# At most three weight chunks in flight on SyncE's DMA queue

### What does this kernel compute?

```python
def swiglu(h, w_in, w_out):
    gate, up = jnp.split(h @ w_in, 2, axis=-1)
    return (jax.nn.silu(gate) * up) @ w_out
...
    for l in range(DEPTH):                       # DEPTH = 2
        x = x + 0.5 * swiglu(rmsnorm(x, norm_g[l, 0]), ffn_w_in[l, 0], ffn_w_out[l, 0])
        h = rmsnorm(x, norm_g[l, 1])
        x = x + m                                # m: conv heads (layer 0) or pooling (layer 1) of h
        x = x + 0.5 * swiglu(rmsnorm(x, norm_g[l, 2]), ffn_w_in[l, 1], ffn_w_out[l, 1])
    y = rmsnorm(x, final_norm_g)
```

### What does the change do?

SyncE now waits, ahead of chunk c, until chunk c-3 has landed on all sixteen DMA engines. The wait for a free ring slot stays. Sizes, order, ring and slots stay too.

```diff
+IN_FLIGHT = 3
...
+def landings(c):
+    return 16 if is_spare(c) else 16 * (ring_order(c) // RING + 1)
...
             def load(c, src, n):
                 if not is_spare(c) and ring_order(c) >= RING:
                     sp.wait_ge(w_used, ring_chunk(ring_order(c) - RING) + 1)
+                if c >= IN_FLIGHT:
+                    sp.wait_ge(w_landed[slot(c - IN_FLIGHT)], landings(c - IN_FLIGHT))
                 sp.dma_start(w[:, slot(c), 0:n], src).then_inc(w_landed[slot(c)], 16)
...
             def landed(c):
-                pe.wait_ge(w_landed[slot(c)], 16 if is_spare(c) else 16 * (ring_order(c) // RING + 1))
+                pe.wait_ge(w_landed[slot(c)], landings(c))
```

### Where does the old version spend its time?

How to read it: one execution, slowest core, us unless ns; L and a number is a source line. 1 busy time by engine, 2 the same in 40 slices (tenths; PEclk the granted TensorE clock), 3 DMA queues, 4 the chain that set the end, 5 groups by cost and what they waited for, 6 DMA issues and landing times.

```text
span 477.5 us, 5928 instructions; the slowest of 8 cores (474.4 to 477.5 us)
## 1 busy us (share of the span) xinstructions
PE 385.5 (81%) x2248; PEld 179.9 (38%) x2248; DVE 62.7 (13%) x199; ACT 68.4 (14%) x187; POOL 14.7 (3%) x25
## 2 busy tenths in 40 slices
PE   2998999999968899999977777776665796675765
PEld 2822236999953523323321222122211532132212
DVE  1300000110388610000000100000001300000001
ACT  2100001200457231111200201010100111010101
POOL 1000000000055000000000000000000000000000
PEclk9999999999998578888888888899999899799899
DMA  7999999999999999999999999999999999999991
GB/s 219 316 339 345 340 340 330 320 336 338 345 345 338 338 336 330 345 340 343 334 342 340 339 345 340 339 336 333 327 343 346 343 346 342 332 338 334 333 332 50
DMA packets 24739, 156.28 MB, mean 327 GB/s; under 512 B 2764, under 2 KB 3788, under 8 KB 9992
## 3 DMA queue, kind: packets, MB, share of 16 engines
q1 hardware_dynamic: 24712, 155.90, 97.0%
HBM read 154.99 MB, written 0.91 MB: 327 GB/s over the span
## 4 chain that ended last, share of the span: by engine, by line
SPq 50%; DMA 21%; PE 20%; issue 4%; DVE 3%; ACT 2%; DVEq 0%; ACTq 0%
SPq L342 49%; PE psum L675 8%; PE psum L703 8%; DMA w_sb<-early_in 7%; DMA w_sb<-late_in 7%; DMA w_sb<-late_out 7%; ACT hidden_room_sb L530 2%; DVE taps_sum_sb L1006 1%; PE psum L623 1%; PE psum L648 1%; DVE taps_sum_sb L1001 0%; PE psum L772 0%; PE psum L767 0%; PE psum L605 0%; DVE norm_room_sb L911 0%
## 5 line engine op out<-in xcount | busy, mean ns | idle before, releaser
L703 PE MATMUL psum<-w_sb,norm_room_sb 128*64 128x512 f32 (+2 forms) x640 | 155.7, 628 | 35.3 <-DMA w_sb<-late_in 28.2
L703 PEld LDWEIGHTS psum<-w_sb,norm_room_sb 128*64 128x64 f32 x640 | 50.2, 151 | 131.9 <-issue 127.1
L703 PE MATMUL psum<-w_sb,hidden_room_sb 128*64 128x512 f32 x260 | 68.3, 651 | 25.3 <-DMA w_sb<-late_out 25.1
L648 PE MATMUL psum<-w_sb,norm_room_sb 128*32 128x512 f32 (+1 forms) x576 | 54.7, 523 | 3.2 <-DMA w_sb<-early_in 3.2
L703 PEld LDWEIGHTS psum<-w_sb,hidden_room_sb 128*64 128x64 f32 x260 | 19.4, 144 | 71.1 <-issue 71.0
L675 PE MATMUL psum<-hidden_room_sb,w_sb 128*128 128x96 f32 x352 | 39.7, 275 | 0.0
L675 PEld LDWEIGHTS psum<-hidden_room_sb,w_sb 128*128 128x128 f32 x352 | 39.5, 192 | 0.4 <-issue 0.4
L648 PEld LDWEIGHTS psum<-w_sb,norm_room_sb 128*32 128x32 f32 x576 | 19.2, 109 | 37.3 <-issue 34.1
L1068 DVE SCALAR_TENSOR_TENSOR w_sb<-psum,r_sb,norm_room_sb 128x512 f32<-128x512 f32 (+1 forms) x9 | 6.4, 706 | 161.0 <-PE psum L703 126.1
L623 PE MATMUL psum<-x_room_sb,w_sb 128*128 128x96 f32 x96 | 13.1, 300 | 9.1 <-DMA w_sb<-early_in 9.1
L563 ACT ACTIVATE norm_room_sb<-psum,r_sb 128x512 f32<-128x512 f32 (+1 forms) x9 | 5.9, 652 | 97.6 <-PE psum L703 97.6
(11 more groups left out here) (94 smaller groups left out, 132.2 us busy)
## 6 DMA issues: line engine op xcount, KB each, us to landing
w_sb<-late_in SPq DMA_DIRECT2D x48, 1024.0 KB, 34.0
w_sb<-late_out SPq DMA_DIRECT2D x31, 1024.0 KB, 31.2
w_sb<-early_in SPq DMA_DIRECT2D x21, 1024.0 KB, 30.4
w_sb<-late_in SPq DMA_DIRECT2D x24, 768.0 KB, 32.0
w_sb<-early_out SPq DMA_DIRECT2D x16, 704.0 KB, 26.6
w_sb<-mix_in SPq DMA_DIRECT2D x10, 1024.0 KB, 29.6
w_sb<-mix_out SPq DMA_DIRECT2D x4, 1024.0 KB, 33.3
w_sb<-late_out SPq DMA_DIRECT2D x3, 512.0 KB, 29.8
```

Source lines behind the costliest of these rows:

```text
L648: mm = pe.matmul(psum[s * GROUP:(s + 1) * GROUP, EARLY_BANK[t] + g, 0:2 * width], xn[:, k, g * GROUP:(g + 1) * GROUP], w[:, slot(c), at + ...
L703: mm = pe.matmul(psum[half_rows(h), b, 0:rhs[h].shape[-1]], lhs[h], rhs[h], start=start, stop=stop)
```

### What were the times without the change?

| | before |
|---|---|
| time, median of 3 runs | 476.39 us (476.07 to 477.07) |
| profiled execution's own time (span of its slowest core) | 477.5 us |
| spans of the eight cores | 474.4 to 477.5 us |
| TensorE matmul busy | 385.5 us (81% of the span) |
| VectorE, ScalarE, GpSimd busy | 62.7, 68.4, 14.7 us |
| moved by DMA | 156.28 MB, mean 327 GB/s |
| share of 16 DMA engines' span, weight queue | 97.0% |

### What was expected?

The prediction took the weight stream through the sixteen DMA engines as the bound. It set 0 to 1 us of engine idling against part of 0.8 us won back at the end: 476.39 plus about 0.4 gives 476.8 us, range 474.6 to 483.

### Faster or slower?

Run time went up by 0.56%.

With at most three chunks in flight the kernel takes 479.41 us (median of 4 runs, 478.57 to 479.65), against 476.27 us (median of 4, 476.07 to 477.07) for the kernel before on the same chip. The ratio is 1.0056, 95% interval 1.0044 to 1.0069: 3.1 us slower by the medians.

What follows compares the result with a forecast made beforehand.

Steps and rivals of the forecast that it cites:

- the three ways: Outcomes for the whole kernel: faster by over 0.2% at 0.22, within 0.2% at 0.38, slower by over 0.2% at 0.40.
- The weight stream bounds the kernel: Whole kernel: DMA engines busy at share 1.00, 341 GB/s; the change matters only through idle engines or faster byte movement.
- A shorter queue by itself saves nothing: Queue cut from about eleven chunks to three: bytes and rate stay, chunks merely wait in SyncE, so no time saved.
- The way from issue to landing without a queue, about 2.3 us: Fixed time of a transfer, from the x_gains load: 3.5 us, of which 404 KB at full rate take 1.2 us.
- Margins of 3.9 us for large and 1.9 us for small chunks, and 0 to 1 us of loss: Work behind the landed chunk (6.2 or 4.2 us) beyond the fixed way; engines further ahead idle, costing 0 to 1 us.
- The strongest way to slower: Engines drift apart by more than the margin at most of some 150 chunks, losing 0.05 us each: 484 us.
- Up to 0.8 us back at the end, from engines kept in step: Last 26 us, share 0.97: the mean engine was idle 0.8 us, part of which engines in step could win back.

### Why was the prediction right in its mechanism and short in its size?

The prediction was 476.8 us, range 474.6 to 483, with slower as the likeliest of the three ways (0.40). Measured were 479.41 us, inside the range and 2.6 us above the point. The forecast rise was 0.4 us and the measured one 3.1 us, so it is the wide range that holds the result, and not the sum.

**The main cause.** Three of the small chunks (704 and 768 KB) are too little work for the DMA queue. When SyncE learns that a chunk has landed on all sixteen engines, the fastest engine has a median of only 2.75 us of work left at 704 KB, and that is hardly more than the some 2.3 us that a transfer needs from issue to landing without a queue. On a second chip, with the wait ahead of the 40 small chunks alone, the kernel took 1.0064 of its time before (487.42 against 484.49 us), with the wait ahead of the other chunks alone 1.0013 (0.9999 to 1.0027), and with four in flight 1.0000. In the stretch of 704 KB chunks the rate of the median core fell from 330 to 315.5 GB/s, with three in flight on the first chip.

**The weight stream bounds the kernel: held.** The chain of the changed kernel is weight DMAs for 96% of the span, and two in flight, which changes no arithmetic, cost 76 us.

**A shorter queue by itself saves nothing: held.** The time to landing fell from 34.0 to 9.3 us for large chunks, and with the limit on these alone the time did not fall.

**The way from issue to landing without a queue, about 2.3 us: usable as a floor.** It came from one load of 404 KB at the start (3.5 us, of which 1.2 are the bytes). Over all cores of the six profiles the same load took 3.1 to 4.3 us, with a median of 3.7, so the fixed part is by the same estimate 1.9 to 3.1 us, and 2.3 us is on the low side. The large chunks with two in flight had a median of 2.09 us of work left on the fastest engine when the next was issued, and took 3.54 us each instead of 3.1. So a margin near that figure is clearly too little, and 2.75 us is still slightly too little. The Trainium skill, DMA: Bandwidth & Descriptors, section "Anatomy of one DMA — SWDGE (gpsimd) path", puts the fixed cost of one DMA issued from GpSimd at about 2.0 us, most of it the receipt of the last byte; the 2.3 us of the trace, for one issued from SyncE, come near it. The same page, "Latency and other measured facts", says that this cost grows with the load on the memory, which would fit a need above 2.3 us here. No run measured it apart.

**Margins of 3.9 us for large and 1.9 us for small chunks, and 0 to 1 us of loss: this is the step that failed.** The margin was the work behind the landed chunk less the 2.3 us of way, and the loss was the term added to the time before. That term was mis-sized. The prediction named the spread of the sixteen engines but had no number for it, and took the small chunks' 1.9 us for enough. The spread was 1.8 us within a 704 KB chunk and 1.6 us within a 768 KB one, which used up nearly the whole of it: 2.75 us were left at 704 KB where some 2.3 are the floor. At 768 KB 3.07 us were left, and those chunks lost time too, so what is needed lies above 2.3 us. The 40 small chunks took 2.64 us more by their increments, 1.33 at 704 and 1.31 at 768 KB, instead of 0 to 1. For the large chunks the same arithmetic held: 3.9 us less a spread of 2.2 leave 1.7, and no loss can be measured in the time. The strongest way to slower, put as engines that drift apart by more than the margin at most chunks, was this very mechanism; it acted at 40 chunks instead of 150, at 2.64/40 = 0.07 us each.

**Up to 0.8 us back at the end, from engines kept in step: not shown.** The spread at the last feed-forward block fell from medians of 5.9 to 9.5 us to 1.5 to 2.4 us, depending on the core, and the share over 440 to 466 us was then 0.99 or 1.00 on seven of the eight cores. Yet the last landing, the mean over the cores, stayed at 466.7 us, while the mean of the sixteen increments of the last chunk came 2.1 us later (465.75 instead of 463.63 us): the mean engine lost time and the last one did not. The timed runs are 3.1 us slower all the same, so no gain at the end is shown, and the two executions can't exclude one. What it would have won back was also small on most cores: over the last 26 us the share before was 0.96 or 0.97 on three cores and 0.99 on the other five.

### What carries over to other kernels?

Bound a prefetch by bytes or by microseconds of work, not by a count of transfers. That is what these runs suggest; no kernel with such a bound was run. What must stand in the queue behind the transfer that is waited for is the fixed way of one transfer plus the spread of the sixteen engines, here by estimate some 2.3 + 2 us and a little more; two chunks of 1024 KB (6.2 us) held it, two of 768 KB (4.6 us) and two of 704 KB (4.2 us) did not. The smallest transfer sets the depth. And read GB/s, not the busy share, when you look for a queue that runs dry: over 78 to 112 us on core 7 the share fell by 2 points (0.99 to 0.97) where the rate fell by 6% (326 to 305 GB/s). In that stretch the mean recorded time of a packet, scaled to 8 KB, rose from 395 to 404 ns over all cores, and the longest 0.5% from 1476 to 1865 ns and up, so recorded packet time seems to take in some of the waiting.

### What did the runs show of the hardware?

The sixteen engines of one queue drifted apart here. With a deep queue the time from the first to the last increment of a chunk grew along the run, from medians of 2.1 to 4.1 us in the first stage to 5.9 to 9.5 us in the last, depending on the core. With three in flight it stayed at 1.3 to 2.6 us in every stage.

Part of what the small chunks lost came back behind them. The 33 chunks of late_out and the one of pool_w took 103.74 us after against 104.94 before, and 104.88 with the wait at small chunks alone against 107.44 with it at large ones alone. On that second chip the small chunks took 5.9 us more by their increments with the wait ahead of them than without, and the whole kernel only 2.3 us more (487.42 against 485.10). The cause stays open.

SyncE's own cost is small: with the limit an issue takes a median of 0.33 us, against a median of 2.7 us for late_in before. The first three whole chunks of the kernel before, issued into a queue still nearly empty on core 0, took 0.43 to 0.50 us each, so the 2.7 us read as a wait for room in a full queue.
